# Leaving out the filler matmuls around routing and the first expert in a two-layer MoE decoder trunk

### What does this kernel compute?

```python
def hierarchical_moe(h, w_group, b_group, w_expert, b_expert, w_gate, w_up, w_down):
    g_logits = xf @ w_group + b_group
    g_idx = argmax(g_logits)
    e_logits = (xf @ w_expert + b_expert).reshape(T, 4, 8)[tok, g_idx]
    top_p, top_i = lax.top_k(softmax(e_logits), 2)
    ...
    def expert_block(args):
        xb, e, gb = args
        hid = jax.nn.silu(xb @ w_gate[e]) * (xb @ w_up[e])
        return (hid @ w_down[e]) * gb[:, None]
    ...
for i in range(2):
    h = h + mix_i(rmsnorm(h, norm_mix[i]))
    h = h + hierarchical_moe(rmsnorm(h, norm_ffn[i]), ...)
return rmsnorm(h, norm_final)
```

### What was edited?

The three calls of `keep_warm`, the helper and its constants are removed. Nothing else moves.

```diff
-WARM = (5, 7, 21)
...
-            def keep_warm(n):
-
-
-                for _ in range(n):
-                    eng.matmul(bank(3), ident, mats[:, 0:4, :].rearrange("p a n -> p (a n)"), start=True, stop=True)
...
             def route(l):
-                keep_warm(WARM[0])
                 eng.wait_ge(r_ms, l + 1)
...
             def blocks(S):
                 slot_table(S.l)
-                keep_warm(WARM[1])
                 turn_rows(S, 0, 0)
...
                 if l == 0:
-                    keep_warm(WARM[2])
                     norm(2, lambda i: project_first(1, i))
```

### What does the profiler show before the change?

One profiled execution on the slowest core, in us unless ns is written; L12 is line 12 of the kernel. 1 busy time (PEld: TensorE's weight loads), 2 busy tenths in 40 slices (PEclk: granted clock), 3 DMA queues, 4 the chain that ended last, 5 costly groups with the idle time before them and its releaser, 6 DMA issues.

```text
span 1793.0 us, 22941 instructions
## 1 busy us (share of the span) xinstructions
PE 1512.4 (84%) x8978; PEld 894.2 (50%) x8978; DVE 354.6 (20%) x736; ACT 292.1 (16%) x563; POOL 240.6 (13%) x535
## 2 busy tenths in 40 slices
PE   7899999889877777778899999997998777777771
PEld 6566564555444444444766666545554444444430
DVE  4445453420000000000312112115000000000003
ACT  2222221101100000000143334200110000000001
POOL 2000000021211111111001101101121111111111
PEclk9999999999999999999999999998999999999996
DMA  8212412569999999996721124025999999999994
GB/s 253 57 36 70 175 47 85 197 239 414 416 416 416 416 415 415 416 416 282 258 71 36 35 76 181 0 94 195 407 415 415 415 415 416 416 416 416 416 380 161
DMA packets 141916, 485.02 MB, mean 271 GB/s; under 512 B 13272, under 2 KB 62504, under 8 KB 107040
## 3 DMA queue, kind: packets, MB, share of 16 engines
q1 hardware_dynamic: 127280, 461.91, 65.1%
q0 software_dynamic: 11200, 17.17, 2.7%
q10 hardware_dynamic: 3376, 5.11, 0.8%
HBM read 479.41 MB, written 23.59 MB: 281 GB/s over the span
## 4 chain that ended last, share of the span: by engine, by line
PE 50%; DMA 42%; DVE 3%; SPq 2%; ACT 1%; issue 1%; POOL 0%; ACTq 0%; POOLq 0%; DVEq 0%
DMA up_w<-in_moe_w_up 28%; DMA RB<-in_moe_w_up 12%; PE banks L1149 11%; PE banks L1432 8%; PE banks L1155 6%; PE banks L1250 6%; PE banks L1447 3%; PE banks L1342 2%; PE banks L1166 2%; PE banks L1331 2%; PE banks L1210 1%; PE banks L1346 1%; PE banks L1144 1%; PE banks L1359 1%; PE banks L1230 1%
## 5 line engine op out<-in xcount | busy, mean ns | idle before, releaser
L1432 PE MATMUL banks<-gate_w,headw 128*64 128x256 f32 x1440 | 164.8, 381 | 46.7 <-DMA gate_w<-in_moe_w_gate 45.2
L1447 PE MATMUL banks<-down_w,headw 128*64 128x512 f32 x720 | 166.1, 602 | 44.2 <-ACT headw L688 34.9
L1019 DVE TENSOR_TENSOR headw<-headw,banks 128x256 f32<-128x256 f32 x66 | 27.8, 422 | 887.4 <-PE banks L1432 887.4
L1432 PE MATMUL banks<-up_w,headw 128*64 128x256 f32 x1440 | 164.7, 381 | 41.9 <-DMA up_w<-in_moe_w_up 41.9
L1149 PE MATMUL banks<-RA,headw 128*128 128x512 f32 x448 | 198.8, 597 | 0.0
L535 POOL DMA_INDIRECT y<-headw x66 | 67.1, 1017 | 766.9 <-ACT headw L693 752.9
L1432 PEld LDWEIGHTS banks<-gate_w,headw 128*64 128x64 f32 x1440 | 108.2, 137 | 119.4 <-issue 45.5
L1432 PEld LDWEIGHTS banks<-up_w,headw 128*64 128x64 f32 x1440 | 100.5, 137 | 104.0 <-DMA up_w<-in_moe_w_up 56.9
L1149 PEld LDWEIGHTS banks<-RA,headw 128*128 128x128 f32 x448 | 83.0, 190 | 103.4 <-issue 102.5
L1155 PE MATMUL banks<-headw,RA 128*128 128x128 f32 x1024 | 122.1, 279 | 0.0
L1155 PEld LDWEIGHTS banks<-headw,RA 128*128 128x128 f32 x1024 | 118.2, 194 | 3.6 <-issue 2.7
(11 more groups left out here) (188 smaller groups left out, 1412.1 us busy)
## 6 DMA issues: line engine op xcount, KB each, us to landing
gate_w<-in_moe_w_gate SPq DMA_DIRECT2D x45, 2048.0 KB, 29.6
up_w<-in_moe_w_up SPq DMA_DIRECT2D x45, 2048.0 KB, 29.0
down_w<-in_moe_w_down SPq DMA_DIRECT2D x45, 2048.0 KB, 29.9
att<-in_moe_w_gate SPq DMA_DIRECT2D x21, 2048.0 KB, 29.9
RB<-in_moe_w_up SPq DMA_DIRECT2D x21, 2048.0 KB, 29.2
RA<-in_moe_w_down SPq DMA_DIRECT2D x21, 2048.0 KB, 29.8
headw<-in_a_w_qkv SPq DMA_DIRECT2D x24, 512.0 KB, 6.2
headw<-in_b_w_qkv SPq DMA_DIRECT2D x24, 512.0 KB, 6.3
```

Source lines behind the costliest of these rows:

```text
L1019: eng.tensor_tensor(hh[b], sg[b], bank(4 + b, FF // 2), ALU.mult).then_inc(S.hh, 1)
L1432: last = eng.matmul(banks[CAP * hf:CAP * hf + CAP, m + b, 0:256], xgT[b][:, k % 4, k // 4, :], w[:, k, 256 * hf:256 * hf + 256], start=(k ...
L1447: last = eng.matmul(banks[CAP * hf:CAP * hf + CAP, 6 + b, :], hT[b][:, q % 2, CAP * (q // 2):CAP * (q // 2) + CAP], wd[:, q, 512 * hf:512 ...
```

### How fast was the old version?

| | us |
|---|---|
| median of 3 runs | 1790.48 (1789.97 to 1790.92) |
| the profiled execution's own time | 1794.93 |
| its span | 1793.0 |
| TensorE busy | 1512.4 (84%) |
| the filler matmuls (L1144), 90 instructions | 346.3 to 353.7, 366.1 to 372.3, 847.8 to 866.1, 1224.9 to 1229.4, 1243.0 to 1249.2 |
| mask sum of layer 1 ready (L948) | 1230.04 |
| first gate product of layer 1 starts, ends | 1250.44, 1254.1 |
| between the layers: first transposes start, second tile's start | 868.23, 871.82 (both behind VectorE) |
| granted clock in 870 to 880 us | 0.66 |

### What happened to the run time?

The edit hardly moved the run time (+0.25%).

| | before | after |
|---|---|---|
| median of 10 runs, us | 1790.22 | 1794.43 |
| lowest and highest, us | 1789.55, 1791.97 | 1792.85, 1799.06 |
| ratio after to before, 95% interval | | 1.0025 [1.0016, 1.0033] |
| the profiled execution's own time, us | 1794.93 | 1793.51 |
| its span, us | 1793.0 | 1791.6 |

What follows compares the result with a forecast made beforehand. It took the serial routing chain to the first gate product's end, then saturated DMA, as the bound. Layer 0 +3 - 1 - 0.4 and layer 1 +3 + 1 - 0.4 gave about +5 us: 1795.5 us, range 1791.5 to 1799.

Steps and rivals of the forecast that it cites:

- That a delay of the first gate product reaches the end in full: Both routing stages: its end frees the buffer for the next weight transfer, so any delay of it delays the expert layer equally.
- That the clock would be at 1.2 GHz at the transposes and the gate product: Behind the slot table: TensorE idles about 5.5 us without fill, so 1.2 GHz again, for 3.5 to 6 us.
- The size of that term: Half clock behind the slot table: 0.6 us on transposes, 1.7 to 3 on gate product, about 3 us per layer.
- the earlier transposes: Both layers: gathered rows landed 0.4 us ahead of the transposes in layer 0, so 0.4 us counted as gained in each.
- The first group in layer 0: Ahead of the rank product: filler ended 2 us behind the mask sum; removal gains about 1 us after half-clock ranks.
- The third group at zero: Between the layers: transposes wait for VectorE and the clock soon fell to 1.2 GHz despite the fill, so no effect.
- the sum of about +5 us: Whole kernel: layer 0 +1.6 us and layer 1 +3.6 us, giving 1795.5 us.
- The strongest way to the other side: Both layers: clock still 2.4 GHz when the gate product starts; only the removed 2 + 0.4 + 0.4 us count, 1787.7 us.

### Why was the prediction right in its outcome, and which steps were wrong?

**The main cause.** The kernel became 0.25% slower (1794.43 us against 1790.22) because TensorE, left idle for 4.5 to 5.3 us behind the slot table, has fallen to 1.2 GHz when the first expert's gate product starts. That product then takes 5.31 and 5.70 us instead of 3.67, in both layers, and its end starts a stream of weight transfers without slack. With only the seven matmuls behind the slot table left out, the kernel took 1795.23 us, +4.1 us [+2.3, +5.7] by the ratio. With these seven alone put back into the kernel without filler, both gate products took 3.67 us again and the loss fell to +2.5 us [+0.9, +4.1], so the times leave open whether they are half of the loss or nearly all of it. In the traces they are worth 3.1 to 3.5 us of routing by most comparisons. A smaller part comes from the ranks, which run at 1.2 GHz without the five matmuls ahead of them (2.34 us instead of 1.3).

**That a delay of the first gate product reaches the end in full: right.** The reading was that its end frees the buffer for the next transfer and that the DMA share is then 1.01. The next gate transfer is issued 0.05 us behind the end of the gate product (at 377.25 us before, 376.31 and 1256.54 us after). With the group behind the slot table doubled, the gate product started 6.5 and 6.4 us later at full clock, and the kernel grew by 12.5 us [+9.8, +15.2]. In seven traces (before, after and five with other counts of filler) the stretch from the first up product to the next layer's second tile was 494.8 to 495.1 us.

**That the clock would be at 1.2 GHz at the transposes and the gate product: right.** The granted clock after is 0.50 in 369 to 374 us, 1.00 in 376 to 380. It had come up to 2.4 GHz behind the slot table (a mean of 0.84 in 364 to 369 us, without one matmul) and fell again before the transposes. The Trainium skill (TensorE: Matmul & The Clock Gate, HAM oscillation — how this bites in real kernels) describes matmul bursts that each start cold because a wait for data lets the clock drop again; the trace agrees, with 5.27 us of waiting for the gathered rows and 1.64 us lost on the gate product behind it.

**The size of that term: too large.** The prediction put it at about 3 us a layer, less 0.4 us for the earlier transposes. Measured between the two profiles: the gate product +1.64 and +2.03 us, the transposes and the copy behind them +0.5 us, the earlier start -0.57 and -1.39 us; together +1.6 and +1.1 us. The filler had held back the transposes by more than the 0.4 us that was read: in layer 1 it was 1.39 us, because the gathered rows arrive 4.45 us behind the slot table there, and 5.27 us behind it in layer 0. The mis-sized terms are the loss at half clock (2.1 and 2.5 us on transposes and gate product, where 2.3 to 3.6 was stated and 3 counted) and this landing.

**The first group in layer 0: true of the trace it was read from, not of two of the other three.** The prediction saw the five matmuls ahead of the ranks end 2 us behind the mask sum and counted -2 + 1 = -1 us. In that trace the ten instructions took 7.45 us, since the clock had fallen in the router's narrow matmuls just ahead of them (0.50 in 346 to 352 us). Of the three other traces with the same group, two had it at 4.54 us: it ended before the mask sum, and the ranks still waited 0.69 us for VectorE. In the third it took 5.91 us and ended 0.7 us behind the mask sum. So leaving it out gains about what was counted where the clock has fallen ahead of it (routing of layer 0 was 0.6 and 0.9 us shorter without it than in the first trace), and costs 0.8 to 1.0 us where the clock has not. In layer 1, where the group took 4.54 us in all four traces, leaving it out cost 0.5 to 0.6 us of routing; the prediction had +1 us. How often either case occurs in layer 0 stays open. The kernel with that group and the 21 matmuls between the layers left out was slower by 2.5 us [+0.9, +4.1], and with that group alone left out by 1.1 us [-0.5, +2.9], an interval that holds the prediction's 0 for both layers.

**Errors that went opposite ways.** The prediction had 5.2 us for the seven matmuls behind the slot table and 0 for the first five. The routing of the traces has 3.2 and 1.6 us, against routing with the clock at 2.4 GHz before the change, and 2.3 and 0.5 us against the mean of the three traces with both groups in place, two of which hold a fall of the clock in layer 0. So the sum of about +5 us came near the measured +4.5 us [+2.9, +5.9] partly by luck.

**The third group at zero: not contradicted.** With it alone left out the kernel took 1791.23 us, +0.7 us [-0.9, +2.1]. The traces show no difference either (5.85 to 7.36 us in the transition with it, 6.06 to 7.29 without). Whether it is worth a few tenths of a microsecond stays open.

**The strongest way to the other side** (the clock still at 2.4 GHz at the gate product, 1787.7 us) was not seen in any of the four gate products without the filler ahead: they took 5.31, 5.70, 5.92 and 5.66 us. Its price was also too low by the prediction's own terms, as it left out the 1 us that the ranks at half clock cost in each layer.

### What carries over to other kernels?

In this kernel filler matmuls paid where three things met: an idle wait of TensorE of some microseconds, then dense matmuls, and behind these something that has no slack (here the first buffer of a saturated weight stream, where each microsecond counted in full). The same filler ahead of work that waits for another engine did nothing that could be measured: the 21 matmuls between the layers (18.3 us of TensorE) moved the time by 0.7 us [-0.9, +2.1]. And before a small wait in a single profile is put into a sum, look at the same instructions in the other layer: here they took 7.45 us in one and 4.54 us in the other, and the difference was the granted clock (0.50 against 1.00). Filler that runs at 1.2 GHz itself can hold up the work behind it, as those 7.45 us did.

### What did the runs show of the hardware?

- The same instructions, in a stage that no kernel changed, ran at different clocks from trace to trace. The 16 matmuls of the last value product took 2.37, 2.38, 3.28, 3.73, 3.96, 4.06 and 4.06 us in the seven traces, each behind the same idle 2.62 us. The Trainium skill (TensorE: Matmul & The Clock Gate, What's actually happening) says that the number of slow matmuls at a start varies from run to run of one kernel; these rows show such a variation in the middle of seven kernels that differ in their filler. The executions of one kernel spread by as much (1792.85 to 1799.06 us after, 1789.55 to 1791.97 us before), but no two traces of one kernel were compared, so that the clock causes this spread is not shown.
- The clock fell without idle time. In layer 0 before the change, TensorE was busy for all of 340 to 346 us with the router's matmuls and transposes, and the granted clock was 1.00 up to 345 us, 0.67 in 345 to 346 and 0.50 in 346 to 352 us. With all filler left out (0.79 in 343 to 344 us) and with only the group between the layers left out (0.90 in 343 to 344 us) it fell at the same matmuls too; in the other four traces, and in layer 1 of all seven, it was 1.00 up to their end.
- The last stretch, from the start of the last long weight transfer to the end, took 72.4 and 72.5 us with the second group doubled and with no filler, and 75.1 to 76.4 us in the other five traces. Two parts of it show: that transfer took 29.0 to 29.1 us in three traces and 30.7 to 31.2 us in four, and the up product behind it took 5.36 us instead of 3.67 in three. What makes the difference was not tried.
